# Down projection: each product of 512 moving columns issued as two of 256

**Profiler page.** The page is one execution under the profiler, slowest core; times in us unless marked ns, Lnnn a source line. Parts: engine busy times, 40 slices in busy tenths (PEclk is TensorE's granted clock), DMA queues, the critical chain, the costliest instruction groups (busy, mean ns, idle before and its releaser), DMA issues.

```text
span 2740.7 us, 41126 instructions
## 1 busy us (share of the span) xinstructions
PE 2685.5 (98%) x15562; PEld 2142.2 (78%) x15562; DVE 1167.3 (43%) x1717; ACT 1022.2 (37%) x1460; POOL 220.5 (8%) x348
## 2 busy tenths in 40 slices
PE   7999999999999999999999999999999999999998
PEld 6776776776776788888888888888888888888787
DVE  6654653653653535333333333333333333334543
ACT  5445535534544425433223332233332222234421
POOL 3101200210111103000000000000000000011300
PEclk9999999999999999999999999999999999999999
DMA  5221231231132323322233222332223322233332
GB/s 169 87 77 63 68 90 59 70 86 63 63 95 95 125 92 108 105 92 99 81 95 108 98 99 82 96 105 99 95 85 95 108 99 92 94 87 108 105 120 75
DMA packets 108136, 255.91 MB, mean 93 GB/s; under 512 B 35288, under 2 KB 37848, under 8 KB 108024
## 3 DMA queue, kind: packets, MB, share of 16 engines
q1 hardware_dynamic: 105920, 247.10, 28.2%
q0 software_dynamic: 2112, 7.34, 0.8%
HBM read 245.43 MB, written 8.98 MB: 93 GB/s over the span
## 4 chain that ended last, share of the span: by engine, by line
PE 71%; issue 18%; POOL 3%; DVE 3%; ACT 2%; DMA 1%; SPq 1%; POOLq 0%; DVEq 0%; ACTq 0%
PE bank L318 23%; PE bank L315 23%; PE bank L319 23%; PE bank L356 1%; POOL probs L1097 1%; POOL scratch_pool L129 1%; DVE w_lo L310 1%; DMA raw<-w_mix 1%; ACT w_hi L303 1%; POOL sg_t L1089 0%; PE bank L481 0%; POOL carried L1124 0%; POOL M_t L1111 0%; PE bank L510 0%; SPq L1319 0%
## 5 line engine op out<-in xcount | busy, mean ns | idle before, releaser
L310 DVE TENSOR_TENSOR w_lo<-raw,w_hi 128x1024 fp32r<-128x1024 f32 (+1 forms) x484 | 546.0, 1130 | 966.2 <-ACT w_hi L303 965.5
L303 ACT ACTIVATE w_hi<-raw 128x1024 fp32r<-128x1024 f32 (+1 forms) x484 | 471.6, 975 | 964.6 <-PE bank L319 941.3
L315 PE MATMUL bank<-hn_hi,w_hi 128*128 128x512 f32 x1664 | 648.1, 389 | 0.0
L319 PE MATMUL bank<-hn_hi,w_lo 128*128 128x512 f32 x1664 | 647.3, 389 | 0.0
L318 PE MATMUL bank<-hn_lo,w_hi 128*128 128x512 f32 x1664 | 647.3, 389 | 0.0
L315 PE MATMUL bank<-in_hi,w_hi 128*128 128x512 f32 x1088 | 455.6, 419 | 30.3 <-DVE in_lo L1689 12.1
L318 PE MATMUL bank<-in_lo,w_hi 128*128 128x512 f32 x1088 | 440.8, 405 | 0.0
L319 PE MATMUL bank<-in_hi,w_lo 128*128 128x512 f32 x1088 | 427.7, 393 | 0.0
L318 PEld LDWEIGHTS bank<-hn_lo,w_hi 128*128 128x128 f32 x1664 | 312.4, 188 | 65.4 <-issue 0.5
L315 PEld LDWEIGHTS bank<-hn_hi,w_hi 128*128 128x128 f32 x1664 | 312.4, 188 | 65.0 <-issue 0.5
L319 PEld LDWEIGHTS bank<-hn_hi,w_lo 128*128 128x128 f32 x1664 | 312.4, 188 | 64.8
(11 more groups left out here) (240 smaller groups left out, 2120.6 us busy)
## 6 DMA issues: line engine op xcount, KB each, us to landing
raw<-w_gu SPq DMA_DIRECT2D x176, 512.0 KB, 3.4
raw<-w_mix SPq DMA_DIRECT2D x116, 512.0 KB, 3.6
raw<-w_down SPq DMA_DIRECT2D x64, 384.0 KB, 3.1
raw<-w_down SPq DMA_DIRECT2D x64, 320.0 KB, 2.8
raw<-ple_gate SPq DMA_DIRECT2D x32, 512.0 KB, 3.5
raw<-w_mix SPq DMA_DIRECT2D x28, 384.0 KB, 3.3
h_t<-xT SPq DMA_DIRECT2D x4, 1024.0 KB, 6.3
out<-h_t POOLq DMA_DIRECT2D x16, 256.0 KB, 2.3
```

The costliest lines, as they stand in the source:

```text
L303: nc.scalar.activation(w_hi[:, ring_slots(par2, half), 0:cols[half]], raw[:, half, 0:cols[half]], ACT.Copy).then_inc(hi_ready, 1)
L310: nc.vector.tensor_tensor(w_lo[:, s, 0:cols[half]], raw[:, half, 0:cols[half]], w_hi[:, s, 0:cols[half]].bitcast(F32), ALU.subtract).then_ ...
L315: nc.tensor.matmul(out, w_h, x_hi, start=start, stop=False, skip_group_check=True)
L319: return nc.tensor.matmul(out, w_l, x_hi, start=False, stop=stop, skip_group_check=True)
```

**Timings so far.**

| | value |
|---|---|
| time of the kernel, median | 2741.69 us |
| span of the profiled execution | 2740.7 us |
| TensorE matmul busy (PE) | 2685.5 us, 98%, 15562 instructions |
| TensorE weight load busy (PEld) | 2142.2 us, 78%, 15562 instructions |
| VectorE / ScalarE / GpSimd busy | 43% / 37% / 8% |
| down projection: `act_hi`, `act_lo` products | 704 in each of three lines, 389 to 390 ns recorded each |
| down projection: weight loads | 704 in each of three lines, 188 ns recorded each |
| share of PE in the chain that ended last | 71% (and 18% issue) |
| granted clock of TensorE | 9 tenths or more in all 40 slices |

**Reference program.**

```python
h = h + y @ w_out[i]
hn = rmsnorm(h, ffn_norm_g[i])
h = h + (jax.nn.silu(hn @ w_gate[i]) * (hn @ w_up[i])) @ w_down[i]
```

**Patch.** In the down projection alone, the six products of a contraction tile are written out by token halves: the three products for tokens 0 to 255, then the three for tokens 256 to 511. Each has a weight load of its own, so each block of weights is loaded twice as often as before. The bank, the contraction order, the waits and the other engines' programs stay as they are; the accumulation is started by the first product of a bank alone.

```diff
+    def six_products(out, s, col, x_hi, x_lo, start, stop):
+        w_h, w_l = w_hi[:, s, col:col + P], w_lo[:, s, col:col + P]
+        for part in range(2):
+            ts = slice(part * SEQ // 2, (part + 1) * SEQ // 2)
+            nc.tensor.matmul(out[:, ts], w_h, x_hi[:, ts], start=start and part == 0, stop=False, skip_group_check=True)
+            nc.tensor.matmul(out[:, ts], w_h, x_lo[:, ts], start=False, stop=False, skip_group_check=True)
+            last = nc.tensor.matmul(out[:, ts], w_l, x_hi[:, ts], start=False, stop=stop, skip_group_check=True)
+        return last
+
...
-                last = three_products(bank[:], ring_slots(par2, half), k * P, x_hi[:, kt, :], x_lo[:, kt, :],
-                                      kt == 0, kt == sum(kts) - 1, burst)
+                if halved:
+                    last = six_products(bank, ring_slots(par2, half), k * P, x_hi[:, kt, :], x_lo[:, kt, :],
+                                        kt == 0, kt == sum(kts) - 1)
+                else:
+                    last = three_products(bank[:], ring_slots(par2, half), k * P, x_hi[:, kt, :], x_lo[:, kt, :],
+                                          kt == 0, kt == sum(kts) - 1, burst)
...
-                        multiply_slab(pe, down_base(c) + 2 * i + j, j, act_hi, act_lo, kts=DOWN_HALVES, side=side)
+                        multiply_slab(pe, down_base(c) + 2 * i + j, j, act_hi, act_lo, kts=DOWN_HALVES, side=side,
+                                      halved=True)
```

More of the change, by code:

```diff
@@ L319, in three_products, with multiply_slab @@
         return nc.tensor.matmul(out, w_l, x_hi, start=False, stop=stop, skip_group_check=True)
-    def multiply_slab(pe, n, par2, x_hi, x_lo, kts=(HALF, HALF), side=None, bank=None, input_ready=None, used=None):
+    def multiply_slab(pe, n, par2, x_hi, x_lo, kts=(HALF, HALF), side=None, bank=None, input_ready=None, used=None,
+                      halved=False):
         if bank is None:
```

**Estimate beforehand.** TensorE was taken to set the pace in the down projection; a pair of half products at 232 to 238 ns in place of 225.8, times 2112, adds 13 to 26 us, giving 2764 us, range 2744 to 2812.

**Outcome.** New time over old: 1.0095, so slower.

The kernel takes 2768.23 us (2766.93 to 2769.54) against 2741.69 us before: a ratio of 1.0095, 95% interval [1.0065, 1.0124], 26.5 us more. The forecast was 2764 us. The profiled execution spans 2767.6 us, 26.9 us more than the one before.

The account below looks back on a forecast made before the run.

Parts of the forecast that it names:

- the path: In the down projection TensorE is busy for all 70.00 us, so all the doubled products and loads show in the time.
- the cost for each product: In the down projection a half product should come every 116 to 119 ns, a pair every 232 to 238 ns.
- its two terms: For a down projection half product: 116 ns if load-bound, or 119 ns as 106.7 of streaming plus 12.5.
- two bounds for the pair: Two half products in the down projection take 232 to 238 ns in place of 225.8, +13 to +26 us over 2112.
- the upper bound: A down projection half product takes 106.7 ns of streaming plus 12.5, so 119 ns, and a pair 238 ns.
- The constant: The 12.5 ns of each 225.8 ns product period in the down projection beyond the 213.3 ns that 512 columns stream.
- The lower bound: A weight load holds its product back by about 116 ns, read from score products of 128 columns; a pair takes 232 ns.
- The rival that was named: A load must run its recorded 0.19 us before its product: pair 376 ns, about 3059 us; slower by over 2% had 0.20.

**Why the prediction was right.**

The forecast was 2764 us, and 2768.2 us was measured: the path and the cost for each product were right, one of its two terms was not. The main cause: a product with a full weight block costs its columns and 13.3 ns more, at 256, 384 and 512 columns alike, and the change adds 2112 products. Measured distances between starts: 226.7 ns with 512 columns (213.3 of streaming), 173.3 with 384 (160.0), 120.0 with 256 (106.7). Each is 13.3 over, which is 32 cycles at the full clock. Then 2112 times 13.3 ns is 28.2 us, less the 0.9 us by which TensorE's wait for the last activations shrank (1.7 to 0.8 us): 27.3 us, where the profiled executions differ by 26.9 and the medians by 26.5.

- That TensorE's stream of products sets the pace, and that all of an added cost shows in the time, held. The change moved the time by the products' cost alone; the other engines were as busy as before and hid as before.
- The prediction gave two bounds for the pair, 232 ns if a weight load holds its product for 116 ns, and 238 ns if every product has a constant cost. It was 240.0: the constant cost, the upper bound, and a little more. The forecast lay between the two, though of two limits that act side by side the slower sets the pace: by its own terms the prediction should have taken 12.5 ns for each of 2112 products, 26.4 us and 2768.1. That this is the measured time to 0.2 us is luck, since the constant is larger and the shorter wait gave a part of it back.
- The constant was put at 12.5 ns and is 13.3. It was worked out from 310 instructions in 70 us, and such a count includes one that began before the stretch and was still running. The starts of the first and the last instruction of a line in a stretch give 226.5 to 226.7 ns in place of 225.8, which is nearly all of the difference.
- The lower bound was misread. Score products of 128 columns that start about 116 ns apart were taken to show what a load costs. But their type takes two cycles a column, and with the 8 ns over the columns that the prediction read at 256, 128 columns alone make 106.7 + 8 = 115 ns. Score products of 384 and 512 columns in the kernel before lie on the same line:

```profile
927.58 0.81 PE L481 MATMUL bank<-k_aug,q_aug 66*128 66x384 f32 x2
931.82 1.02 PE L481 MATMUL bank<-k_aug,q_aug 66*128 66x512 f32 x2
...
L481 PE MATMUL bank<-k_aug,q_aug 66*128 66x512 f32 x32 | 16.4, 592 | 0.0
L481 PE MATMUL bank<-k_aug,q_aug 66*128 66x384 f32 x32 | 13.0, 485 | 0.0
```

  Read from the starts, two passes lie mostly 114, 221, 327 and 434 ns apart at 128, 256, 384 and 512 columns, each time 7 to 8 ns over two cycles a column. So these rows show no cost of a load.
- That a limit near 116 ns does exist, most likely the loads', makes the term right by luck: with four products of 128 columns in place of two of 256, one came every 111.7 ns, where the columns need 53.3 (3205.6 us, 17% slower). The Trainium skill's "TensorE: Matmul & The Clock Gate" gives, under "LDWEIGHTS (loading the stationary operand)", columns divided by 1.2 in nanoseconds, an estimate of 106.7 for 128 columns; this run comes out 5% above it. At 256 columns the limit stands 8.3 ns below the pace and doesn't bind.
- The rival that was named, a load that must run its recorded 0.19 us before its product starts (a pair of 376 ns, 3059 us), did not happen: products started 120 ns apart, each 117 to 118 ns after the start of a load recorded at 192 ns. The recorded duration holds a tail that the next product needn't wait for.
- Of the other ways in which the six products could have cost time, another order was measured: with all products of one weight block in a row the kernel took 2770.0 us, the same. And halving the gate and up products too, in other loops on other data, made 6336 added products in all and cost 13.0 ns for each (2825.5 us).

What in a product takes the 13.3 ns stays open. With only 64 columns of each weight block, products of 256 columns came every 113.3 ns in three of the four stages and every 120.0 ns in most of the first, and products of 512 came every 230.3 ns. So the number of weight columns has a part in it, through the load or through the output rows, but half blocks follow no rule that these runs show. That the load bounds the pace at 256 columns with full blocks is not needed to explain any number: the constant read at 384 and 512 columns, where a load that takes 111.7 ns has 60 ns and more to spare, gives the 120.0 by itself.

**What to carry to other kernels.**

Where TensorE runs without gaps, cost a split of the moving operand by the added products times a constant that the trace already holds for products of the same type and weight block: the distance between two starts less the columns at the granted clock (13.3 ns here, 6% of 512 columns, 12.5% of 256; the score products, of another type and with 66 rows, had 7 to 8 ns). Take that distance from the first and last start of one line, not from a count in a window and not from recorded durations. Then look for the floor below it: here a full fp32r weight block came no faster than one in 111.7 ns, so products shorter than about 240 columns (111.7 less 13.3 ns, at 2.4 GHz, an estimate: no length between 128 and 256 was run) would be paced by their loads.

**What the runs showed of the hardware that was not expected.**

- The same instructions can keep two paces. With half weight blocks and 256 columns, the products came 113.3 ns apart until a wait that put 0.78 us between two starts, and 120.0 ns apart from there to the end of that stage, with recorded durations of 276 and 283 ns; later stages went through a like wait (0.66 to 0.69 us) and kept 113.3. Why is open.
- With half weight blocks and 512 columns, the distance between starts ran through values from 224 to 236 ns where with full blocks it was 226 or 227 in nearly all cases: less weight to load made the pace slower (230.3 ns) and uneven.
- The Trainium skill's "TensorE: Matmul & The Clock Gate" lists, under "Back-to-back issue gap", 262 cycles for an isolated product of 256 columns and 518 for 512, 6 more than the columns. This kernel's products are not isolated: in these fp32r streams with a load for each product it was 288 and 544, 32 more, and for such streams the measurement decides.
